# A second row per token from each of the first eight expert tiles

### Which function is being tuned?

```python
ids = jnp.take_along_axis(cidx, pos, axis=-1)
gates = jax.nn.softmax(vals, axis=-1)
...
ug = jnp.take(u_tab, ib, axis=0)
vg = jnp.take(v_tab, ib, axis=0)
h = jnp.einsum('td,tkd->tk', xb, ug)
a = (jax.nn.gelu(h.astype(jnp.float32), approximate=False) * gb).astype(xb.dtype)
return jnp.einsum('tk,tkd->td', a, vg)
```

### Which lines change?

Each token may use two rows from each of the tiles 0 to 7, and one from each of 8 to 27, so that there are 36 lanes where there were 28. The second lane has its own quad of matmuls into its own bank, and its own sum on VectorE. The tests for the borrowed rows are four instructions, not one; the matmuls and copies over the lanes go in three parts of 14, 14 and 4 tokens. The borrowed sums start two tiles later (`j - 6` for `j - 4`), and the indices of table v are written at tile 16, not 14.

```diff
+LENT_TWICE = 8
+LANES = LENT_TO + LENT_TWICE
+TOKENS = 14
...
@@ tensor
-            pe.wait_ge(lsel_act, 2)
+            pe.wait_ge(lsel_act, len(THIRDS))
...
+                if j < LENT_TWICE:
+                    wait_unit(pe, ("u", j))
+                    for n in range(NQ):
+                        mm(PS[n * T:(n + 1) * T, AGAIN_BANKS[j % 2], :], LSEL[:, LENT_TO + j, :],
+                           RING[:, slot_of(("u", j)), n * QW:(n + 1) * QW], start=True, stop=True,
+                           skip_group_check=True)
                 quad(("u", j), LSEL[:, j, :], LENT_BANKS[j % 2], True, True)
...
-            for n in range(2):
-                r = mm(PS[:, LENTH_BANKS[n], 0:TOPK * LENT_TO], ONES[:, :],
-                       LOOSE[:, n * TOPK:(n + 1) * TOPK, :].rearrange("p t j -> p (t j)"), start=True, stop=True)
+            for n, tokens in enumerate(THIRDS):
+                r = mm(PS[:, LENTH_BANKS[n], 0:(tokens.stop - tokens.start) * LANES], ONES[:, :],
+                       LOOSE[:, tokens, :].rearrange("p t j -> p (t j)"), start=True, stop=True)
@@ vector
-            ch.link(v.scalar_tensor_tensor(
-                out=LENT.rearrange("p (n t) j -> p n (t j)", n=2), in0=PS[:, COUNT_BANK:COUNT_BANK + 2,
-                                                                          0:TOPK * LENT_TO],
-                scalar=0.0, in1=LOOSE.rearrange("p (n t) j -> p n (t j)", n=2), op0=ALU.is_equal, op1=ALU.mult))
+            for n in range(2):
+                tokens = slice(n * TOPK, (n + 1) * TOPK)
+                counted = PS[:, COUNT_BANK + n, 0:TOPK * LENT_TO].rearrange("p (t j) -> p t j", t=TOPK)
+                ch.tag(v.scalar_tensor_tensor(out=LENT[:, tokens, 0:LENT_TO], in0=counted, scalar=0.0,
+                                              in1=ASKED[:, tokens, :], op0=ALU.is_equal, op1=ALU.mult))
+                ch.tag(v.scalar_tensor_tensor(out=LENT[:, tokens, LENT_TO:LANES], in0=counted[:, :, 0:LENT_TWICE],
+                                              scalar=1.0, in1=ASKED[:, tokens, 0:LENT_TWICE],
+                                              op0=ALU.is_equal, op1=ALU.mult))
+            ch.wait()
...
+                    if k < LENT_TWICE:
+                        ch.link(v.scalar_tensor_tensor(
+                            out=BIAS[:, :, :].rearrange("p h k -> p (h k)"), in0=PS[:, AGAIN_BANKS[k % 2], :],
+                            scalar=1.0, in1=X1[:, :], op0=ALU.mult, op1=ALU.mult,
+                            accum_out=PH[:, LENT_TO + k:LENT_TO + k + 1]))
...
-            placing = {3: load_keys, 6: place_keys, 9: moves, 14: moved_rows}
+            placing = {3: load_keys, 6: place_keys, 9: moves, 16: moved_rows}
...
-                due = max(0, min(j, LENT_TO, (j - 4) * 4 // 3))
+                due = max(0, min(j, LENT_TO, (j - 6) * 4 // 3))
...
-                    for n in range(2):
-                        tokens = slice(n * TOPK, (n + 1) * TOPK)
+                    for n, tokens in enumerate(THIRDS):
                         r = v.tensor_tensor(LOOSE[:, tokens, :], LENT[:, tokens, :],
-                                            PS[:, LENTH_BANKS[n], 0:TOPK * LENT_TO]
-                                            .rearrange("p (t j) -> p t j", t=TOPK), ALU.mult)
+                                            PS[:, LENTH_BANKS[n], 0:(tokens.stop - tokens.start) * LANES]
+                                            .rearrange("p (t j) -> p t j", j=LANES), ALU.mult)
```

More of the change, by code:

```diff
@@ L250, in hybrid_block_kernel @@
         HT = sb("hidden_t", [P, T])
-        PH = sb("lent_parts", [P, LENT_TO])
+        PH = sb("lent_parts", [P, LANES])
         IDS = sb("experts", [P, 2, TOPK], U32)
@@ L282, in hybrid_block_kernel @@
         SEL = part(XT[:, :, :], "p k s -> p (k s)", 0, TILES, T)
[L283 to L287, removed]
+        WHICH = part(GS[:, :, :], "p b c -> p (b c)", 0, T, TILES)
+        LENT = part(XT[:, :, :], "p k s -> p (k s)", T * LANES, T, LANES)
+        LSEL = part(XT[:, :, :], "p k s -> p (k s)", 2 * T * LANES, LANES, T)
+        ASKED = part(XT[:, :, :], "p k s -> p (k s)", 0, T, LENT_TO)
+        LOOSE = part(XT[:, :, :], "p k s -> p (k s)", 0, T, LANES)
         ALLIDS = XT.rearrange("p k s -> p (k s)")
@@ L296, in hybrid_block_kernel @@
         LIKE_ENGINE, DIAG = CONST[:, 0:P], KEYS
-        RAW = part(XT[:, :, :], "p k s -> p (k s)", 2 * TILES * T, 2, TOPK * TILES)
+        RAW = part(XT[:, :, :], "p k s -> p (k s)", 2 * T * LANES, 2, TOPK * TILES)
         FIRSTF, ROWF = (part(X[:, 1, :], "p c -> p c", n * TILES, TILES) for n in range(2))
@@ L321, in hybrid_block_kernel @@
         OWNER_BANK, SEL_BANKS = 7, (1, 2)
-        COUNT_BANK, LSEL_BANKS, LENT_BANKS, LENTH_BANKS = 2, (0, 1), (3, 6), (2, 4)
+        COUNT_BANK, LSEL_BANKS, LENT_BANKS, AGAIN_BANKS, LENTH_BANKS = 2, (0, 1, 2), (3, 6), (1, 2), (2, 4, 1)
+        THIRDS = [slice(n, min(n + TOKENS, T)) for n in range(0, T, TOKENS)]
         TURN_LENT, TURN_GATE, TURN_H = 3 * TILES, 4 * TILES, 5 * TILES
@@ L865, in _ @@
                         r = mm(PS[:, COUNT_BANK + n, 0:TOPK * LENT_TO], EARLIER,
-                               LOOSE[:, n * TOPK:(n + 1) * TOPK, :].rearrange("p t j -> p (t j)"),
+                               ASKED[:, n * TOPK:(n + 1) * TOPK, :].rearrange("p t j -> p (t j)"),
                                start=True, stop=True)
@@ L874, in _ @@
                 for n in range(NQ):
-                    r = mm(PS[n * T:(n + 1) * T, LSEL_BANKS[t // TOPK],
-                              (t % TOPK) * LENT_TO:(t % TOPK + 1) * LENT_TO],
+                    r = mm(PS[n * T:(n + 1) * T, LSEL_BANKS[t // TOKENS],
+                              (t % TOKENS) * LANES:(t % TOKENS + 1) * LANES],
                            SPREADS[t // TOPK][:, t % TOPK, n * T:(n + 1) * T], LENT[:, t, :],
                            start=True, stop=True, skip_group_check=True)
-                if t % TOPK == TOPK - 1:
+                if t % TOKENS == TOKENS - 1 or t == T - 1:
                     r.then_inc(lsel_mm, 1)
@@ L1051, in _ @@
             nc.scalar.preload_act_table(ACT.Gelu)
-            for n in range(2):
+            for n, tokens in enumerate(THIRDS):
                 act.wait_ge(lsel_mm, n + 1)
-                copy(LSEL[:, :, n * TOPK:(n + 1) * TOPK].rearrange("p j t -> p t j"),
-                     PS[:, LSEL_BANKS[n], 0:TOPK * LENT_TO].rearrange("p (t j) -> p t j", t=TOPK)) \
-                    .then_inc(lsel_act, 1)
+                copy(LSEL[:, :, tokens].rearrange("p j t -> p t j"),
+                     PS[:, LSEL_BANKS[n], 0:(tokens.stop - tokens.start) * LANES]
+                     .rearrange("p (t j) -> p t j", j=LANES)).then_inc(lsel_act, 1)
             act.wait_ge(keys_ready, 1)
@@ L1329, in _ @@
             ch.link(v.tensor_copy(GATET[:, :], PS[:, OWNER_BANK, TURN_GATE:TURN_GATE + T]))
-            v.tensor_tensor(LOOSE, OWNERT[:, 2, :].unsqueeze(2).to_broadcast([P, T, LENT_TO]),
+            v.tensor_tensor(ASKED, OWNERT[:, 2, :].unsqueeze(2).to_broadcast([P, T, LENT_TO]),
                             LANE[:, 1:LENT_TO + 1].unsqueeze(1).to_broadcast([P, T, LENT_TO]),
@@ L1430, in _ @@
                     dve.wait_ge(lent_read, LENT_TO)
-                    v.tensor_tensor(LOOSE, SAME_T[:, 0:T].unsqueeze(2).to_broadcast([P, T, LENT_TO]),
-                                    PH[:, :].unsqueeze(1).to_broadcast([P, T, LENT_TO]),
+                    v.tensor_tensor(LOOSE, SAME_T[:, 0:T].unsqueeze(2).to_broadcast([P, T, LANES]),
+                                    PH[:, :].unsqueeze(1).to_broadcast([P, T, LANES]),
                                     ALU.mult).then_inc(parts_ready, 1)
```

### Where does the old version spend its time?

How to read it: one execution, slowest core, us unless ns; L and a number is a source line. 1 busy time by engine, 2 the same in 40 slices (tenths; PEclk the granted TensorE clock), 3 DMA queues, 4 the chain that set the end, 5 groups by cost and what they waited for, 6 DMA issues and landing times.

```text
span 606.8 us, 6582 instructions; the slowest of 8 cores (602.8 to 606.8 us)
## 1 busy us (share of the span) xinstructions
PE 425.4 (70%) x2792; PEld 156.9 (26%) x2792; DVE 187.0 (31%) x375; ACT 62.0 (10%) x132; POOL 169.2 (28%) x203
## 2 busy tenths in 40 slices
PE   0499999999858965566656467677556666396665
PEld 0333366766513352011002002111311100251000
DVE  2610000000021310010003003867999999710002
ACT  0202010000112202100002001450200000010000
POOL 4020112121221121111111111310657788326100
PEclk9996999999877986557566656596667665579666
DMA  8999999999999999999999999999999999999992
GB/s 243 337 333 347 333 327 348 341 341 341 327 336 347 342 340 345 315 341 345 345 345 345 318 343 345 343 345 343 307 346 342 340 348 313 334 345 342 348 308 82
DMA packets 29645, 199.59 MB, mean 329 GB/s; under 512 B 4972, under 2 KB 5244, under 8 KB 5376
## 3 DMA queue, kind: packets, MB, share of 16 engines
q0 software_dynamic: 27648, 193.31, 93.7%
q1 hardware_dynamic: 864, 5.51, 2.9%
q10 hardware_dynamic: 1104, 0.35, 0.3%
HBM read 206.92 MB, written 0.26 MB: 341 GB/s over the span
## 4 chain that ended last, share of the span: by engine, by line
DMA 54%; PE 26%; issue 11%; DVE 5%; ACTq 1%; POOL 1%; ACT 1%; DVEq 0%; POOLq 0%
PE ps L563 8%; DMA ring<-in_peer_u,experts 8%; DMA ring<-in_wq 7%; DMA ring<-in_pleg 7%; DMA ring<-in_wout 7%; DMA ring<-in_gate 7%; DMA ring<-in_battn 7%; DMA gates<-in_lam 6%; PE ps L644 6%; DMA ring<-in_peer_v,second_table_rows 5%; PE ps L742 2%; DVE x_rows L1423 2%; PE ps L617 2%; PE ps L577 1%; PE ps L918 1%
## 5 line engine op out<-in xcount | busy, mean ns | idle before, releaser
L563 PE MATMUL ps<-ring,x_t 128*32 128x512 f32 x480 | 89.7, 846 | 44.6 <-DVE bias L1377 25.6
L1423 DVE SCALAR_TENSOR_TENSOR x_rows<-ring,x_rows 128x2048 f32<-128x2048 f32 x32 | 73.2, 2287 | 1.2 <-DMA ring<-in_peer_u,experts 0.7
L563 PE MATMUL ps<-ring,probs 128*32 128x512 f32 x256 | 49.9, 874 | 29.1 <-DMA ring<-in_wq 14.9
L644 PE MATMUL ps<-x_t,ring 128*128 128x256 f32 x256 | 59.0, 390 | 2.0 <-DMA ring<-in_k 2.0
L546 POOL DMA_INDIRECT ring<-in_peer_v,second_table_rows x32 | 50.0, 1562 | 31.6 <-PE ps L563 15.9
L644 PEld LDWEIGHTS ps<-x_t,ring 128*128 128x128 f32 x256 | 49.2, 194 | 14.6 <-issue 4.1
L536 POOL DMA_INDIRECT ring<-in_peer_u,first_table_rows x24 | 40.9, 1704 | 39.8 <-DVE first_table_rows L1353 24.3
L563 PE MATMUL ps<-ring,own_t 128*32 128x512 f32 x256 | 38.2, 696 | 10.0 <-DMA ring<-in_gate 10.0
L563 PEld LDWEIGHTS ps<-ring,x_t 128*32 128x32 f32 x480 | 13.7, 128 | 114.4 <-DVE bias L1377 57.6
L563 PE MATMUL ps<-ring,k_t 128*32 128x512 f32 x128 | 27.0, 944 | 17.1 <-DMA ring<-in_wout 17.1
L1226 DVE BATCH_NORM_STATS2 bn<-ps 128x6 f32<-128x512 f32 x2 | 1.4, 700 | 107.4 <-PE ps L563 107.4
(11 more groups left out here) (284 smaller groups left out, 432.4 us busy)
## 6 DMA issues: line engine op xcount, KB each, us to landing
ring<-in_gate POOLq DMA_DIRECT2D x32, 1024.0 KB, 37.5
ring<-in_wout POOLq DMA_DIRECT2D x16, 1024.0 KB, 44.3
ring<-in_wq POOLq DMA_DIRECT2D x16, 1024.0 KB, 43.9
ring<-in_pleg POOLq DMA_DIRECT2D x16, 1024.0 KB, 43.6
ring<-in_poolq POOLq DMA_DIRECT2D x13, 1024.0 KB, 39.6
ring<-in_k POOLq DMA_DIRECT2D x8, 1024.0 KB, 30.3
ring<-in_bpool POOLq DMA_DIRECT2D x8, 1024.0 KB, 29.8
ring<-in_v POOLq DMA_DIRECT2D x8, 1024.0 KB, 43.3
```

The source lines that it names most:

```text
L563: r = mm(PS[n * T:(n + 1) * T, bank, :], stationary, RING[:, s, n * QW:(n + 1) * QW], start=start, stop=stop, skip_group_check=True)
L644: r = mm(PS[:, K_BANKS + h // 2, (h % 2) * S:(h % 2 + 1) * S], RING[:, slot_of(unit), c:c + VD], XT[:, k, :], start=(k == 0 and h % 2 == 0 ...
L1423: v.scalar_tensor_tensor(out=PRODUCT, in0=RING[:, slot_of(unit), :], scalar=1.0, in1=XREP, op0=ALU.mult, op1=ALU.mult, accum_out=H[:, j:j ...
```

### How fast was the old version?

| | us |
|---|---|
| median of 3 runs | 608.74 (608.49 to 609.24) |
| the profiled execution | 608.63 |
| its span on the slowest core (core 4) | 606.8 |
| spans of the eight cores | 602.8 to 606.8 |

### What happened to the run time?

The kernel now needs 1.1% more time.

The changed kernel takes 615.33 us (median of 5 runs, 614.87 to 616.33) against 609.24 us before in the same runs: a ratio of 1.0107, interval 1.0095 to 1.012. It is 6.1 us slower, outside the range that was given.

A forecast was written before the change was run, and what follows sets the result against it. The prediction took the DMA's fetched bytes to bound the kernel while its queue held work, with VectorE's added time hidden by slack. Its sum was 608.7 - 1.2 = 607.5 us, range 606.3 to 609.7.

The forecast's parts named there:

- The DMA sets the end, so bytes decide as long as the queue never runs dry: From 430 us on, VectorE and DMA are both full; DMA stays at 1.01 while VectorE idles, so fetched bytes decide.
- strongest rival: VectorE falls behind beyond the slack, engines run dry near 555 us, 2 to 3 us idle: 610.5 us; chance of slower 0.16.
- About 58 more rows are skipped, 1.2 us: Second loans from tiles 0 to 7 save about 58 rows at 24 ns: 1.4 us, less skipped entries, 1.2 us.
- VectorE is held up by 9 to 10 us of its own work and 1 to 2 us of waits for TensorE: Eight more sums, wider tests and products: 9 to 10 us; eight more quads add 1 to 2 us around tiles 9 to 12.
- The slack is about 14 us less 1.4: Fifteenth v tile lands near 557.3 us, the next is issued at 541.45; VectorE's delay within this slack leaves DMA unaffected.

### Why was the prediction wrong?

**The main cause.** The change makes VectorE's last dot of the u tiles 11.8 us later (526.1 to 537.9 us on core 4). The weights of the v tiles are made from the last dot, and no slot of the 15-slot ring that holds a v tile is freed before they are there. So v tile 15 was issued 13.35 us later on that core, the DMA queue ran empty, and the DMA stood idle for 8.0 us between 545 and 560 us where it had stood idle for 0.3. That time comes back nowhere, since the DMA sets the end: as medians of the eight cores, the idle time near 550 us grew by 6.9 us and the span by 6.0 us. Sixteen spare sums on VectorE, added alone to the kernel before, delayed tile 15 by 12.2 us and cost 8.1 us (ratio 1.0132, 1.0099 to 1.0166). The changed kernel without its eight second sums, and with the small step `moves` three dots later, took 0.9 us less than the kernel before (ratio 0.9986, 0.9973 to 1.0). The same kernel with the sums put back took 5.4 us more on the same chip (620.72 against 615.31 us).

**"The DMA sets the end, so bytes decide as long as the queue never runs dry": right, and the condition failed.** The prediction named an empty queue as its strongest rival, at 610.5 us with 2 to 3 us of idle DMA, and that rival is what happened, with 7 us of it.

**"About 58 more rows are skipped, 1.2 us": the rows were right.** The queue moved 0.39 to 0.62 MB less per core, 48 to 76 rows. Where only a short gap opened (median 1.5 us), in the change without its second sums and with `moves` three dots later, the time was 0.9 us below before (0 to 1.7). In the changed kernel the gain is lost, by this argument: all saved rows are of table u and come ahead of the gap, so they make the queue run dry sooner and leave the end where the issue of tile 15 puts it. No run isolates that.

**"VectorE is held up by 9 to 10 us of its own work and 1 to 2 us of waits for TensorE": the total was right, 11.8 us, by luck.** Two errors cancel. Its own work came to 6.8 us: 5.9 us for the eight second sums and about 0.9 us for wider operations. The waits for TensorE came to 5.0 us: a new wait of 3.6 us before the step `moves`, which reads a row that TensorE makes behind four borrowed tiles, and 1.4 us more for TensorE's products over the borrowed parts. Runs agree with these shares. From the first dot to the last, the median of the eight cores was 93.7 us before and 105.1 us in the changed kernel. It was 101.9 us with `moves` three dots later, and 96.1 us with the second sums taken out as well. Behind the last dot the matmuls were slower too: on core 4 the stretch from there to tile 15 grew from 15.35 to 16.9 us, and its median over the cores from 15.5 to 16.5 us. The granted clock on core 4 was 0.50, that is 1.2 GHz, from 527 to 554 us; the kernel before had 0.50 up to 536 us and 1.00 from 538 to 541 us.

**"The slack is about 14 us less 1.4": the step that failed.** I took the slack from 541.45 us, the issue of tile 15, to 557.3 us, where TensorE was released by the landing of tile 14 (15.85 us, written down as about 14). The runs put it near 5 us: a delay of 3.3 us costs nothing, 6.2 us cost 1.2 us, 8.3 to 8.5 us cost 2.8 to 4.6 us, and 11.4 to 12.2 us cost 6.3 to 8.1 us. What the landing hides can be read from the bytes. In the kernel before, q0 moved this much from 552 us to the end (core 4):

```profile
q0 software_dynamic: 2458, 14.14, 77.3%
```

In the changed kernel the 17 last tiles, all that come behind the gap, move this much (553 us to the end):

```profile
q0 software_dynamic: 2448, 14.15, 71.9%
```

So before, the work queued ahead of tile 15 would have lasted on average to 552.0 us, not to 557.3. A tile has landed when the slowest of the 16 DMA engines has moved its rows; by then the others are well into the next tiles. The Trainium skill, "DMA: Bandwidth & Descriptors", section "Why a DMA increments its semaphore by 16 and not by 1", says that the engines of one transfer finish independently; the trace agrees, with 16 small packets for each transfer, and with a queue that drains by degrees (share 0.89, 0.53, 0.13 in successive stretches from 545 to 552 us) instead of stopping at once. From the 10.5 us between 541.45 and 552.0 the saved rows take 1.4 us, and from the issue of tile 15 at 554.80 us to its first packet at 556.35 us it takes 1.6 us more (share 0.00 up to 556 us). That leaves about 7.5 on core 4. Core 4 is one of the best placed. Counted back by the same 2448 packets, the work ahead of tile 15 in the kernel before lasted 7.5 to 10.9 us beyond its issue on the eight cores, median 9.8, which leaves 6.8 us at the median and 4.5 to 5.3 us on cores 0, 1 and 3. The rest, down to the measured 5, I put to uneven engines at both edges of the gap (0.69 and 0.80 after it, while the queue is short); this is argued and no run isolates it.

**TensorE's part and the later start.** They act mostly through VectorE's waits. Calling the `moves` step before dot 12 and not before dot 9 removes the 3.6 us wait: beside the unaltered change on one chip, 611.58 against 615.43 us. Away from that wait, the eight extra quads and the later start of the borrowed sums cost nothing that can be measured, since both are in the kernel that took 0.9 us less than before. How the wait of 3.6 us divides between the doubled quads and the later start is open: in the trace TensorE first idles 8.81 us until the first borrowed sum, now two dots later, frees a bank, and then runs four quads where two were due. No run has the one without the other.

The Trainium skill, "Perfetto Trace Analysis", section "Optimization Strategy", says that the most contended engine can change over the time of a kernel, and speaks of optimizing within each such regime. The trace agrees: the page has VectorE at 31% of the span before, while it is busy 49.58 of 50 us from 450 to 500 us. The prediction did look there, and still judged how far it could slip by the wrong event.

### What carries over to other kernels?

When a saturated queue is to cover a delay elsewhere, measure how long it really lasts: count the bytes still to be moved at a time, from the end backwards, and take off the start of the next transfer. Do it for every core, since the least covered one may set the time. The landing of the last queued tile is the time of the slowest of 16 engines and overstates it; here about 5 us were free where the landing suggested 14. Bytes saved ahead of a point at which the queue runs dry should be worth nothing (argued here, not measured alone), and an engine that is full in one stage should not be given 6 us of work there to save 1.4 us of transfer.

### What did the runs show that was not expected?

- A VectorE step of 0.35 us cost 3.85 us by its place alone: `moves` before dot 9 made VectorE wait for a row that TensorE makes behind the fourth borrowed tile, while TensorE waited for VectorE's sums to free its banks.
- The 8.6 us by which tile 15 came forward in the run without the second sums (121.3 to 112.7 us after the first dot) has two parts, since that kernel also had `moves` three dots later: 3.6 us for `moves` alone and 5.0 us for the eight sums.
- Up to the gap the queue hid the damage: the DMA share in 527 to 541 us was 1.01 before and after, while the last dot was already nearly 12 us late.
